# Selected value pages landed two keys to a partition

### Which function is being tuned?

```python
past_n = cache_nsa[page_table].reshape(B, past, 4, N_KV_B, HEAD_DIM)
rows = [jnp.concatenate([past_n[:, :, i], new], axis=1) for i, new in enumerate((kc, vc, ks, vs))]
...
s2 = jnp.einsum('btghd,btgnld->btghnl', q, ks).astype(jnp.float32) * scale
p2 = masked_softmax(s2.reshape(B, Tq, N_KV_B, HPG, n_top * SLC_BLOCK), smask)
o_slc = jnp.einsum('btghk,btgkd->btghd', p2.astype(vs.dtype),
                   vs.reshape(B, Tq, N_KV_B, n_top * SLC_BLOCK, HEAD_DIM))
```

### Which lines change?

Before, a page of values lands with one key to a partition, on all 128 partitions, in 256 columns (1 KB a row). After it, an even page lands on partitions 0 to 63 and the odd page behind it on partitions 64 to 127, each with two keys to a partition in the same 512 columns (2 KB a row). The number of transfers and of bytes is the same. For every block of 256 score columns the first turn takes the even columns and the second the odd ones, so that partition p of the turned weights answers to the key that lies on partition p. The matmuls over the values are unchanged.

```diff
+        def two_keys(rows):
+
+            return rows.rearrange("a (p e) n -> (a p) (e n)", e=2)
...
+            def value_pages(key, first):
+                found = [page(sp, first + j) for j in range(0, 8, 2)]
+                rows, full = later_room(key)
+                for q, pg in enumerate(found):
+                    sp.dma_start(rows[0:P // 2, 512 * q:512 * q + 512], two_keys(dram["nsa_v"][bass.ds(pg, 1)])).then_inc(full, 16)
...
-                    later_pages(("vs", h, i), first_page(h, i), lambda pg: dram["nsa_v"][bass.ds(pg, 1)], range(0, 8, 2))
+                    value_pages(("vs", h, i), first_page(h, i))
...
-                    src = dram["nsa_t"][pg, 2] if name == "ks" else dram["nsa_v"][pg]
-                    act.dma_start(rows[:, 256 * j:256 * j + 256], src.rearrange("a p n -> (a p) n")).then_inc(full, 16)
+                    if name == "ks":
+                        into, src = rows[:, 256 * j:256 * j + 256], dram["nsa_t"][pg, 2].rearrange("a p n -> (a p) n")
+                    else:
+                        into, src = rows[P // 2:P, 256 * j - 256:256 * j + 256], two_keys(dram["nsa_v"][pg])
+                    act.dma_start(into, src).then_inc(full, 16)
...
                     for j in range(4):
-                        mm = pe.transpose(dst[:, P * j:P * j + P], src[:, P * j:P * j + P], ident)
+                        if n < 4:
+                            keys = src[:, 2 * P * (j // 2):2 * P * (j // 2) + 2 * P].rearrange("p (k e) -> p e k", e=2)[:, j % 2, :]
+                        else:
+                            keys = src[:, P * j:P * j + P]
+                        mm = pe.transpose(dst[:, P * j:P * j + P], keys, ident)
```

### What does the profiler show before the change?

One profiled execution on the slowest core, in us unless ns is written; L12 is line 12 of the kernel. 1 busy time (PEld: TensorE's weight loads), 2 busy tenths in 40 slices (PEclk: granted clock), 3 DMA queues, 4 the chain that ended last, 5 costly groups with the idle time before them and its releaser, 6 DMA issues.

```text
span 2468.7 us, 29997 instructions
## 1 busy us (share of the span) xinstructions
PE 1763.0 (71%) x9899; PEld 969.4 (39%) x9899; DVE 1274.6 (52%) x2392; ACT 353.9 (14%) x797; POOL 845.3 (34%) x595
## 2 busy tenths in 40 slices
PE   8999999989997887778665657869533333355335
PEld 6777766554696655556412213118200000000000
DVE  0600112373597775556969362345788754454651
ACT  0001110331320001110201020022200010021111
POOL 0000000000014543333324242333465677767662
PEclk9999999999998998888886868979655555555556
DMA  9989999899499999999999999999999999999998
GB/s 386 367 346 363 371 385 372 325 344 371 180 391 369 408 406 409 407 408 406 401 389 410 354 381 399 420 421 421 420 421 417 422 421 422 422 421 421 422 422 336
DMA packets 213308, 961.23 MB, mean 389 GB/s; under 512 B 23841, under 2 KB 89378, under 8 KB 122754
## 3 DMA queue, kind: packets, MB, share of 16 engines
q0 software_dynamic: 84432, 626.26, 61.6%
q1 hardware_dynamic: 92914, 300.39, 31.5%
q10 hardware_dynamic: 35808, 32.65, 3.9%
HBM read 952.73 MB, written 14.88 MB: 392 GB/s over the span
## 4 chain that ended last, share of the span: by engine, by line
DMA 44%; PE 41%; DVE 5%; issue 4%; ACTq 4%; POOL 1%; ACT 1%; SPq 0%; POOLq 0%; DVEq 0%
DMA sb<-in_peer_v,sb 27%; PE bank L1107 14%; DMA sb<-in_nsa_t 9%; PE bank L1530 5%; PE bank L1805 4%; DMA sb<-in_peer_u,sb 3%; PE bank L1416 3%; PE bank L1463 3%; PE bank L1178 2%; DMA sb<-in_nsa_v 2%; PE bank L1206 2%; DVE sb L2486 2%; ACTq L440 2%; DMA sb<-in_w_out 1%; ACTq L948 1%
## 5 line engine op out<-in xcount | busy, mean ns | idle before, releaser
L1805 PE MATMUL bank<-sb 128*32 128x512 f32 x2304 | 471.8, 868 | 488.7 <-DMA sb<-in_peer_v,sb 453.8
L2596 POOL DMA_INDIRECT sb<-in_peer_v,sb x288 | 499.6, 1735 | 592.9 <-PE bank L1805 529.1
L2486 DVE CUSTOM_DVE_ANT_1 sb<-sb 128x2048 f32<-128x2048 f32 x192 | 439.9, 2294 | 316.5 <-DMA sb<-in_peer_u,sb 313.1
L2596 POOL DMA_INDIRECT sb<-in_peer_u,sb x288 | 337.3, 1171 | 437.6 <-DVE sb L2486 214.9
L1805 PEld LDWEIGHTS bank<-sb 128*32 128x32 f32 x2304 | 61.2, 127 | 805.7 <-DMA sb<-in_peer_v,sb 733.7
L1107 PE MATMUL bank<-sb 128*128 128x288 f32 x1408 | 353.0, 411 | 7.5 <-DMA sb<-in_tokens_t 7.5
L1530 PE MATMUL bank<-sb 128*128 128x256 f32 x1024 | 282.0, 436 | 90.0 <-DMA sb<-in_nsa_t 81.3
L2486 DVE CUSTOM_DVE_ANT_0 sb<-sb 128x2048 f32<-128x2048 f32 x96 | 219.9, 2293 | 161.6 <-DMA sb<-in_peer_u,sb 152.9
L1107 PEld LDWEIGHTS bank<-sb 128*128 128x128 f32 x1408 | 266.7, 191 | 92.9 <-issue 13.9
L1530 PEld LDWEIGHTS bank<-sb 128*128 128x128 f32 x1024 | 250.2, 310 | 133.2 <-DMA sb<-in_nsa_t 95.4
L1066 ACT ACTIVATE sb<-sb 128x32 f32<-128x32 f32 x288 | 86.7, 316 | 720.2 <-PE bank L1805 426.8
(11 more groups left out here) (376 smaller groups left out, 1499.8 us busy)
## 6 DMA issues: line engine op xcount, KB each, us to landing
sb<-in_a_k SPq DMA_DIRECT2D x128, 512.0 KB, 7.4
sb<-in_a_v SPq DMA_DIRECT2D x128, 512.0 KB, 7.1
sb<-in_w_in SPq DMA_DIRECT2D x43, 1024.0 KB, 9.3
sb<-in_w_out SPq DMA_DIRECT2D x32, 1024.0 KB, 11.8
sb<-in_w_query SPq DMA_DIRECT2D x32, 1024.0 KB, 10.2
sb<-in_nsa_t SPq DMA_DIRECT2D x200, 128.0 KB
sb<-in_nsa_t ACTq DMA_DIRECT2D x184, 128.0 KB
sb<-in_nsa_v SPq DMA_DIRECT2D x64, 128.0 KB
```

Source lines behind the costliest of these rows:

```text
L1805: mm = pe.matmul(bank[g % 2][32 * c:32 * c + 32, :], diag[j % 4], rows[:, 512 * c:512 * c + 512], start=(s in FIRST), stop=(s in LAST), sk ...
L2486: dve.tensor_tensor_reduce(out=u, in0=u, in1=replica(g), scale=1.0, scalar=0.0, op0=ALU.mult, op1=ALU.add, accum_out=act16[:, r % 2, j:j + ...
L2596: pool.indirect_dma_start(rows[j % 4], None, dram[table], bass.IndirectOffsetOnAxis(ap=idx, axis=0)).then_inc(full[j % 4], 16)
```

### How fast was the old version?

| | us |
|---|---|
| median of 3 runs | 2464.76 (2464.64 to 2468.64) |
| span of the profiled execution | 2468.7 |
| TensorE matmul busy in it | 1763.0 (71%) |
| VectorE busy | 1274.6 (52%) |
| GpSimd busy | 845.3 (34%) |
| ScalarE busy | 353.9 (14%) |
| bytes moved | 961.23 MB, mean 389 GB/s |

### What did the forecast say?

The prediction took the DMA engines to bound the kernel from about 1160 us to the end. Larger rows (3.5 us) and sooner pages (1 us) gave 2464.8 - 4.5, about 2460.3 us, range 2453 to 2468.

### Did it help?

Slower: a run takes 1.1% more time than it did.

The changed kernel takes 2494.49 us (2490.72 to 2495.34, 4 runs) against 2464.77 us for the kernel before: ratio 1.0113, interval 1.01 to 1.0126, so it is slower by 25 to 31 us.

What follows compares the result with a forecast made beforehand.

Steps and rivals of the forecast that it cites:

- way to the slower side: Value page loads: landing on 64 partitions makes a 2 KB row 100 ns against 88, 6 us lost, 2471 us; slower 0.15.
- What bounds the stretch: From about 1160 us to the end: DMA engines bind, full at 422 GB/s with gathers alone, so savings there are kept.
- The price of a larger row: Value page loads: 16.8 MB in 2 KB rows save 5.1 us of all engines, of which 3.5 us was taken.
- If 2 KB halves that excess: Value page loads: 1 KB rows cost 9.7 engine-us a MB over large ones; halving it saves 4.9 a MB.
- The term for sooner pages: Near 1370 us: earlier pages shorten TensorE's 32.5 us wait and the DMA hole of about 2 us; gain 1 us.
- The turns: Transposes with a stride of two columns: they lie in TensorE time with slack, so nothing was counted.

### Why was the prediction wrong?

**Forecast 2460.3 us, measured 2494.49.** The forecast was a small gain, at the edge of what can be told from no change, in a range of 2453 to 2468 us. The outcome was a loss of 25 to 31 us, four to five times the 6 us that the prediction gave to its way to the slower side.

**The main cause** is that each page lands on 64 neighbouring partitions, 0 to 63 or 64 to 127. While such transfers run, the packets beside them get dearer, those of the expert gathers above all. A gather packet of 8 KB took 388 ns instead of 322 in the window from 1520 to 1560 us, and the rate there fell from 401 to 345 GB/s at the same DMA share of 1.02. Summed over the run the gathers took 22.7 us more of all 16 engines, of 27.2 us that all packets took more, and the two profiled executions are 23.4 us apart. That it is the place of landing was shown by moving nothing else: with the pages on every second partition, the same 64 rows of 2 KB each, the kernel took 2462.95 us (2465.52 us for the kernel before, run beside it; part of its values met the wrong weights, with no dearer matmuls) and gather packets 316.6 ns on average, as before the change. With each page on 64 neighbouring partitions but in rows of 1 KB it still took 2490.67 us.

From 1360 to 1370 us, with values landing, the rate was 327 GB/s with the halves and 419 GB/s with every second partition. Two halves in flight together did not make up for each other: with even pages to the lower and odd pages to the upper half, on two queues (1.68 and 1.62 MB from 1335 to 1375 us), the rate was 343 GB/s on average against 377 before. Neighbouring partitions across both halves were not tried, and what in the chip makes a landing in one half dear was not shown by any run.

**What bounds the stretch: right.** The prediction said that the DMA engines bind the kernel from about 1160 us to the end, and that what changes in their work is kept. The kernel after was 22.5 us behind near 1535 us, when the last values were landing, and 21.9 us behind at the same gather packet near 2100 us. What was gained was kept as well: the kernel with rows of 2 KB on all partitions was 8.2 us ahead of the kernel before at packet 16384 and 8.4 us at packet 36864.

**The price of a larger row: right, with all partitions in play.** The prediction took 3.5 us of gain from rows of 2 KB, out of 4.9 engine-us a MB. In a kernel with rows of 2 KB across all 128 partitions such a row took 87.0 ns where two of 1 KB took 96.4 (2 x 48.2), and the rows of 1 and 2 KB together 5.8 us less of all engines, for a forecast 5.1. The time was 2461.85 us, 0.9982 of before with an interval of 0.9972 to 0.9992. That kernel also had half as many transfers, two pages in each (half of them not the selected ones), and what this gave was not measured apart. On 64 neighbouring partitions the row took 105.1 ns, more than two small ones.

**The step that failed** is the one that priced the change by size of row alone: "If 2 KB halves that excess". It took a row's price from transfers that all cover 128 partitions and carried it to transfers that cover 64. None of the rows read said what a half landing costs, since nothing in the kernel before landed that way while the DMA engines were full. In place of the 3.5 us gained, the rows of 1 and 2 KB took 3.4 us more and the gathers, whose packets it left at their old price without a reason, 22.7 us more.

**The way to the slower side was named, but mis-sized.** It said that landing on 64 partitions could make a row of 2 KB cost 100 ns, and with that 2471 us. The row cost 105 ns, but the two small ones that it replaced cost 98 ns and not 88 (50.3 us of all engines over 16384 rows): the 44 ns a row came from all 2304 packets of the queue, and 256 of them are of 4 bytes. So the rows of 1 and 2 KB account for only 3.4 us. The term left out is more than six times as large: what the landing does to the other traffic. Some 53400 gather packets began after 1200 us, and 6.8 ns more on average for each (322.1 for 315.3) is 22.7 us over 16 engines.

**The term for sooner pages: wrong.** The prediction gave 1 us to pages that arrive earlier, so that TensorE waits less and the DMA engines don't run dry. TensorE waited 41.4 us for value pages instead of 32.5. The dip near 1370 us did vanish, and with it every slice of 1 us under 100 GB/s from 1160 to 1600 us, of which the kernel before had five; what closed them there is not shown, and the loss stood all the same. With the landing on every second partition the wait shrank to 28.9 us, and one such slice was left. So pages that come sooner go with fewer gaps, as the prediction had it, but only with a landing that costs nothing; how many microseconds this is worth was not measured apart.

**The turns: right.** The transposes with a stride of two columns took 411 ns for 422.

### What carries over to other kernels?

When transfers share full DMA engines with others, ask of a new layout not only how long its rows are but which partitions one transfer covers. Before giving a DMA half of the partitions side by side, try every second partition, or a transfer that spans all of them: here that alone was worth some 30 us of 2494. And price a change in shared traffic by what it does to all packets, not only to its own; a sum of packet durations by queue and size, before and after, showed where the cost lay.

### What did the runs show of the hardware that was not expected?

- A slow landing was not paid by its own queue alone. With 8192 rows landing on half of the partitions, 74144 packets of 8 KB of the same engines rose from 316.7 to 321.6 ns on average, and from 322 to 388 ns in a window where the two meet.
- 64 partitions with a step of two behaved as 128 did: 86.3 ns for a row of 2 KB, against 87.0 ns on all 128 and 105.1 ns on 64 neighbouring ones.
- Starting a transfer of 64 rows took SyncE 469 to 475 ns, one of 128 rows 333 ns, at 2 KB a row. It cost nothing here: the kernel with every second partition had it too (475 ns) and was no slower than before (2462.95 us for 2465.52).
- A DMA share of 1.02 says that the engines are occupied, not how well: it stood beside 401 and beside 345 GB/s.
